# Layer two's last key block in two matrix products instead of three, summed in a bank of the scores

## The diff under test

In layer two the last key block of fifteen heads goes in two products (the high values against high and low probabilities side by side, 256 columns, and the low values against the high ones, 128 columns) into the bank of the scores of the last query block. ScalarE then copies 256 columns of that bank, VectorE's `gate` adds the two halves to the head's output, and the next head's scores of that bank wait for the copy. The copy stands behind both silus of an odd step; the table of exponentials is loaded behind the copy. Two `split_o` of layer one move one step later on VectorE, and the unread products at the start are nine instead of eleven.

```diff
-WARM, WARM_BANK = 11, 7
+WARM, WARM_BANK = 9, 7
+def last_bank(n):
+    return T_BANK + 2 if n < HEADS else S_BANK + 2
-        last_high, last_low = score[:, 0:P], score[:, P:2 * P]
+        last_both = score[:, SEQ:SEQ + 2 * P]
+        last_high, last_low = last_both[:, 0:P], last_both[:, P:2 * P]
 # TensorE, scores
+                    if n > HEADS and S_BANK + i - 1 == last_bank(n - 1):
+                        pe.wait_ge(last_read, n)
+            def last_key_block(n, high, low):
+                cols = slice(T_OFF[QB - 1], COLS)
+                out = ps[:, last_bank(n), 0:2 * P]
+                pe.matmul(out, high, pT_both[:, :, cols], start=True, stop=False)
+                return pe.matmul(out[:, 0:P], low, pT_hi[:, cols], start=False, stop=True)
 # TensorE, output_of_pair
-                for j in range(QB):
+                for j in range(QB - 1):
...
+                pe.wait_ge(scores_read, n * QB + QB)
+                vs = slice((QB - 1) * P, SEQ)
+                last_key_block(n, pair_hi[:, head, vs], pair_lo[:, head, vs]).then_inc(o_done, 1)
 # ScalarE, read_last
-                act.activation(score[:, 0:2 * P], ps[:, T_BANK + 2, 0:2 * P], ACT.Copy).then_inc(last_read, 1)
+                act.activation(last_both, ps[:, last_bank(n), 0:2 * P], ACT.Copy).then_inc(last_read, 1)
 # ScalarE, head_b
                 if hd % 2:
                     silu(n, hd - 1, tile + 2)
+                if hd % 2 and hd < HEADS - 1:
+                    silu(n + 1, hd, tile + 3)
+                if hd:
+                    read_last(n)
                 if hd < HEADS - 1:
                     if hd % 2:
-                        silu(n + 1, hd, tile + 3)
                         act.preload_act_table(ACT.Exp)
 # VectorE, gate
-                if n < HEADS:
+                if n < 2 * HEADS - 1:
                     dve.wait_ge(last_read, n + 1)
                     end = ps[:, T_BANK, (QB - 1) * P:SEQ]
                     dve.tensor_tensor(end, end, last_high, ALU.add).then_inc(high_added, 1)
                     dve.wait_ge(high_added, n + 1)
                     dve.tensor_tensor(end, end, last_low, ALU.add).then_inc(low_parts_added, 1)
 # VectorE, head_a
+                if hd == HEADS + 1:
+                    split_o(0, 0)
+                    split_o(0, 1)
...
-                if hd == HEADS:
-                    split_o(0, 0)
-                    split_o(0, 1)
```

More of the change, by code:

```diff
@@ L475, in output_of_pair @@
                     pe.matmul(out, high, pT_lo[:, cols], start=False, stop=False)
-                    last = pe.matmul(out, low, pT_hi[:, cols], start=False, stop=(j == QB - 1))
-                last.then_inc(o_done, 1)
+                    pe.matmul(out, low, pT_hi[:, cols], start=False, stop=(j == QB - 2))
+                pe.wait_ge(scores_read, n * QB + QB)
+                vs = slice((QB - 1) * P, SEQ)
+                last_key_block(n, pair_hi[:, head, vs], pair_lo[:, head, vs]).then_inc(o_done, 1)
             def output(n, high, low):
@@ L484, in output @@
                     if n < HEADS and j == QB - 1:
-                        out = ps[:, T_BANK + 2, 0:2 * P]
-                        pe.matmul(out, high[:, vs], pT_both[:, :, cols], start=True, stop=False)
-                        last = pe.matmul(out[:, 0:P], low[:, vs], pT_hi[:, cols], start=False, stop=True)
+                        last = last_key_block(n, high[:, vs], low[:, vs])
                         continue
```

## The computation

```
q, k, v, z = split(rmsnorm(h) @ w_in, 4)         # 4 x 2048 columns
q, k = rotary(q) * 128 ** -0.5, rotary(k)
# three dilated windows, mixed by their softmax weights
o = sum(alpha[g] * band_attention(q, k, v, window[g], dilation[g]) for g in range(3))
h = h + (o * silu(z)) @ w_out
```

## Baseline

| | |
|---|---|
| time, median of 3 runs | 926.62 us (926.34 to 926.74) |
| profiled execution: its time, its span | 925.72 us, 923.9 us |
| TensorE busy | 916.1 us, 99% of the span |
| VectorE, ScalarE, GpSimd busy | 640.8, 431.1, 551.4 us |
| chain that ended last: TensorE, VectorE | 95%, 2% |
| TensorE's waits in the whole trace | 1.1, 0.5, 0.2 and 0.2 us, all outside layer two's heads |
| layer one's copy of the last block's sums, L836, 128x256 | 0.38 us at 331.08 us |
| granted TensorE clock | 0.998 of full speed |

### One profiled run, no edit

One profiled execution on the slowest core, in us unless ns is written; L12 is line 12 of the kernel. 1 busy time (PEld: TensorE's weight loads), 2 busy tenths in 40 slices (PEclk: granted clock), 3 DMA queues, 4 the chain that ended last, 5 costly groups with the idle time before them and its releaser, 6 DMA issues.

```text
span 923.9 us, 13252 instructions
## 1 busy us (share of the span) xinstructions
PE 916.1 (99%) x4747; PEld 792.8 (86%) x4747; DVE 640.8 (69%) x1428; ACT 431.1 (47%) x791; POOL 551.4 (60%) x413
## 2 busy tenths in 40 slices
PE   9999999999999999999999999999999999999997
PEld 8898888888888888888898898989898898988886
DVE  7898898677777751147878686878778686875213
ACT  6765333455555643253443445442543435454335
POOL 2776544555655544457666776667666677674544
PEclk9999999999999999999999999999999999999999
DMA  9322322111111123222222222221222222222422
GB/s 334 136 95 74 123 101 92 46 46 64 52 46 46 55 83 114 92 91 70 91 93 92 91 70 68 93 91 70 72 89 92 92 76 68 86 92 70 137 68 92
DMA packets 24113, 81.99 MB, mean 89 GB/s; under 512 B 2672, under 2 KB 2928, under 8 KB 24048
## 3 DMA queue, kind: packets, MB, share of 16 engines
q1 hardware_dynamic: 23760, 80.62, 26.0%
q10 hardware_dynamic: 288, 0.52, 0.2%
HBM read 79.04 MB, written 2.10 MB: 88 GB/s over the span
## 4 chain that ended last, share of the span: by engine, by line
PE 95%; DVE 2%; POOL 1%; issue 0%; DMA 0%; ACT 0%; DVEq 0%; ACTq 0%; POOLq 0%
PE ps L360 17%; PE ps L362 17%; PE ps L361 17%; PE ps L395 3%; PE ps L394 3%; PE ps L393 3%; PE ps L512 3%; PE ps L514 3%; PE ps L513 3%; PE ps L502 3%; PE ps L504 3%; PE ps L503 3%; PE ps L458 2%; PE ps L445 2%; PE ps L446 2%; PE ps L447 2%
## 5 line engine op out<-in xcount | busy, mean ns | idle before, releaser
L1466 POOL TENSOR_TENSOR w_lo<-w_raw,w_hi 128x1024 fp32r<-128x1024 f32 x136 | 328.7, 2423 | 172.9 <-ACT w_hi L715 172.1
L360 PE MATMUL ps<-u_hi,w_hi 128*128 128x512 f32 (+1 forms) x712 | 275.6, 387 | 0.3 <-POOL w_lo L1466 0.2
L362 PE MATMUL ps<-u_hi,w_lo 128*128 128x512 f32 (+1 forms) x712 | 274.5, 386 | 0.0
L361 PE MATMUL ps<-u_lo,w_hi 128*128 128x512 f32 (+1 forms) x712 | 274.3, 385 | 0.0
L360 PEld LDWEIGHTS ps<-u_hi,w_hi 128*128 128x128 f32 x712 | 133.6, 188 | 26.2 <-DVE u_lo L1068 0.6
L362 PEld LDWEIGHTS ps<-u_hi,w_lo 128*128 128x128 f32 x712 | 133.6, 188 | 26.0
L361 PEld LDWEIGHTS ps<-u_lo,w_hi 128*128 128x128 f32 x712 | 133.7, 188 | 25.3
L715 ACT ACTIVATE w_hi<-w_raw 128x1024 fp32r<-128x1024 f32 x136 | 141.8, 1054 | 28.3 <-DMA w_raw<-weights 18.7
L1247 DVE STREAM_TRANSPOSE bias_a<-neg_s 32x320 f32<-32x320 f32 x240 | 120.6, 503 | 25.2 <-POOL neg_s L1513 22.1
L823 ACT ACTIVATE probs<-neg_s,neg_max 128x128 f32<-128x128 f32 (+3 forms) x128 | 70.5, 552 | 51.8 <-DVE neg_max L1229 51.8
L1523 POOL TENSOR_TENSOR pT_both<-bias_a,pT_both 128x896 fp32r<-128x896 f32 (+1 forms) x30 | 46.6, 1574 | 70.5 <-ACT pT_both L843 70.5
(11 more groups left out here) (226 smaller groups left out, 1741.5 us busy)
## 6 DMA issues: line engine op xcount, KB each, us to landing
w_raw<-weights SPq DMA_DIRECT2D x136, 512.0 KB, 3.3
gated<-x_rows SPq DMA_DIRECT2D x4, 512.0 KB, 8.1
h<-x_turned SPq DMA_DIRECT2D x7, 256.0 KB, 6.0
out<-gated SPq DMA_DIRECT2D x6, 256.0 KB, 2.0
w_raw<-weights SPq DMA_DIRECT2D x4, 256.0 KB, 5.0
table<-rope_tables SPq DMA_DIRECT2D x2, 512.0 KB, 7.4
neg_s<-weights SPq DMA_DIRECT2D x1, 512.0 KB, 7.1
table<-last_gains SPq DMA_DIRECT2D x1, 512.0 KB, 4.2
```

Source lines behind the costliest of these rows:

```text
L360: pe.matmul(out, w_hi[:, g % SLOTS, blk], u_hi[:, k, tokens], start=(at == 0), stop=False)
L361: pe.matmul(out, w_hi[:, g % SLOTS, blk], u_lo[:, k, tokens], start=False, stop=False)
L362: last = pe.matmul(out, w_lo[:, g % SLOTS, blk], u_hi[:, k, tokens], start=False, stop=(at == KT - 1))
L1466: pool.tensor_tensor(w_lo[:, g % SLOTS, :], w_raw[:, g % 2, :], w_hi[:, g % SLOTS, :].bitcast(F32), ALU.subtract).then_inc(w_lo_ready, 1)
```

## On the chip

New time over old: 1.0085, so slower.

The kernel after takes 934.35 us (median of 6 runs, 933.78 to 935.11), the kernel before 926.50 us (6 runs, 926.34 to 926.78): 7.85 us more, a ratio of 1.0085 with a 95% interval of 1.0072 to 1.0098. The profiled execution of after took 935.11 us, the longest of its six, and its span is 933.2 us where it was 923.9.

A forecast was written before the change was run, and what follows sets the result against it. TensorE bounds layer two before, but the lengthened VectorE, ScalarE and GpSimd loop makes it wait: seven pairs 11.9 us, first odd step 1.35 more, about 3 back, net some 10 us. Forecast 936.6 us, between 929 and 940.

The forecast's parts named there:

- The second loop: Layer two's heads: VectorE, ScalarE and GpSimd run a loop almost as long as TensorE's; the change lengthens it beyond its slack.
- The odd step: Layer two, odd heads: silu, copy, hand-over and two additions behind the second gate product start the gate 1.35 us later.
- The even step: Layer two, even heads: the two additions follow the turned blocks of h, so the gate starts 0.35 us later.
- the slack: VectorE's idle time before layer two's gate: 0.40 us odd, 0.31 us even; a pair then needs some 1.7 us more.
- What is given back once: Layer two: TensorE's lead over the loop and a shorter last odd step together take back about 3 us.
- TensorE's lead over the loop: Layer two: TensorE is ahead of the other engines' loop by one to two microseconds, which offsets loss once.
- a shorter last odd step: End of layer two: the last odd step has no second silu; part of the about 3 us taken back.
- TensorE's saving: Layer two's last key block: one of three products gone saves some 0.11 us a head, 1.7 us over fifteen heads.
- The side parts: The moved splits and the unread products fill idle time and count for nothing.

## Review

### Why the prediction was right in cause and direction, and too large by two microseconds

The prediction was 936.6 us, some 10 us more; the kernel took 934.35. The main cause of the slower time: the copy and the two additions lie in a loop through VectorE, ScalarE and GpSimd that leads from one head's gate to the next and had almost no slack. The kernel without the additions and without VectorE's wait for the copy, all else as changed, took 924.46 us; with them it took 934.35.

- **The second loop.** The prediction said that VectorE's gate had only 0.40 us of idle time before it in an odd step and 0.31 in an even one, and that more than this was put in. Right: after the change the gate has none, and a pair of heads takes 52.97 us instead of 51.65. TensorE's three products put back, with the copy and the additions kept, still took 934.72 us, so its own work no longer mattered.
- **The odd step.** Second gate product, silu, copy and additions in a row were to cost 1.35 us a step. The gate did move from 0.40 to 1.71 us behind that product, 1.31 more, but the step grew by only 1.17. With the copy alone moved ahead of that silu, the time fell to 928.25 us, so 6.1 of the 7.85 us hang on that order.
- **The even step.** The additions behind the turned blocks of h were to cost 0.35 us. The gate moved from 0.31 to 0.69 us behind these blocks, 0.38 more, but the step grew by only 0.14.
- **The term that was mis-sized is the slack: 1.7 us for a pair was forecast where 1.31 was measured.** The prediction counted as slack only the idle time before the gate and put the rest of the loop at no slack. There was some, as these rows show, first of the kernel before, then of the kernel after:

```profile
619.93 1.28 ACT L895 ACT_TABLE_LOAD   x1
619.95 0.28 PE L447 MATMUL ps<-k_both,v_lo 128*128 128x256 f32 x1
...
620.37 0.29 DVE L1226 TENSOR_TENSOR neg_s<-ps,bias_b 128x128 f32<-128x128 f32 x1
...
621.22 0.40 ACT L823 ACTIVATE probs<-neg_s,neg_max 128x128 f32<-128x128 f32 x1
...
646.53 0.29 DVE L1226 TENSOR_TENSOR neg_s<-ps,bias_b 128x128 f32<-128x128 f32 x1
```

```profile
626.57 0.40 ACT L837 ACTIVATE probs<-neg_s,neg_max 128x128 f32<-128x128 f32 x1 [0.79 <-DVE neg_max L1246]
...
652.14 0.28 DVE L1243 TENSOR_TENSOR neg_s<-ps,bias_b 128x128 f32<-128x128 f32 x1
```

Behind an even gate, the mask of the scores began 0.75 us after the gate's start (646.53 against 645.78); its program waits for TensorE's scores, and the last product that it needs came late. The rows show this behind the odd gate: that product ends 0.14 us before the mask begins (619.95 + 0.28 to 620.37). After the change the scores are there, and the mask begins 0.61 us behind the gate's start (652.14 against 651.53). Behind an odd gate, the first exponential began 1.58 us after the gate's start (621.22 against 619.64), held by the load of its table; after, 1.32 us (626.57 against 625.25), held by the mask. So a later gate gave back 0.14 us in the odd step that follows an even gate, and 0.26 us in the even step that follows an odd one. 1.31 - 0.14 and 0.38 - 0.26 are 1.17 and 0.12, against the 1.17 and 0.14 by which the steps grew.

- **What is given back once.** The prediction took 3 us back for TensorE's lead over the loop and a shorter last odd step. The profile shows 1.5: the last odd step grew by 0.51 us instead of 1.17, and the delay of the gates, 10.18 us at the fifteenth head, is 9.3 us at the end. This term was too large, as the loss of a pair was, so the two errors partly cancelled in the total. With the measured terms the sum is 7 x 1.31 + 1.30 for the first odd step - 1.5, or 9.0 us, and with 0.4 us from earlier stages it comes to the profile's 9.3. The terms are read from that same profile, so this sum places the loss and does not test it.
- **TensorE's saving.** 0.11 us a head was predicted, 0.10 measured (0.28 to 0.18 us), but the loop hid it. It showed only in the kernel without the additions, where a pair of heads took 51.47 us, 0.18 less than before.
- **The side parts.** The prediction gave them nothing; with eleven unread products at the start and the two splits at their old place the kernel took 935.55 us, no faster than with them.

The profiled executions differ by 9.4 us (935.11 against 925.72) and their spans by 9.3, where the medians differ by 7.85: that of the kernel after was 0.76 us over its median, that of the kernel before 0.78 us under its own. 0.4 us of this is a late start of the former: the inverse of the first norm came at 26.46 us instead of 25.07, and layer one made up all but 0.41 us of that before layer two's first scores. Where the other 1.1 us lie is open.

### What to carry to other kernels

An engine that is 99% busy and never waits does not prove that the others have room: follow the loop from one step of an engine to its next, and add up where in it an engine waits for something that does not hang on the operation to be lengthened. Here the waits of 0.40 and 0.31 us for the busy engine, and 0.14 and 0.26 us further on, where a mask waited for that engine and an exponential for the load of its table, were all there was in 51.65 us for a pair of heads. Work moved off the busy engine has to go beside that loop, not into it: with the same copy put ahead of the second silu instead of behind it, each odd step took 1.13 us less.

### What the runs showed of the hardware

By occupancy TensorE is the most contended engine in both kernels (99% and 98%), with VectorE at 69% and 70%. The Trainium skill, "Perfetto Trace Analysis", section "Identifying the Most-Contended Engine", says to improve first the engine with the highest occupancy, and to judge TensorE's headroom by weight loads and arithmetic instead. Weight loads fell from 86% to 85% busy; none of these shares showed that a loop of three engines, busy for 47 to 70%, set the pace after the change. The chain that ended last did, with TensorE's part of it down from 95% to 51%.

A load of ScalarE's table took 1.28 us, and the next activation began 0.01 us behind it (621.18 + 1.28 to 622.47, in the kernel with the copy put ahead of the second silu). The Trainium skill, "ScalarE: Activation LUTs", section "What ACT_TABLE_LOAD costs", gives about 1283 ns for the load and about 1380 ns more for a drain; the trace agrees on the first and shows no second.
